# One copy of the attention bias lines in DRAM, laid out mirrored and read with reversed columns

## Chip, cores and metric

One Trainium2 chip, all 8 cores, one program on each. The time is device microseconds of the slowest core. Three timed runs of the kernel before gave 276.94, 277.35 and 279.07 us, median 277.35.

## What is computed

One decoder block over a sequence of 2048 tokens with 1024 channels. From one normalised projection of the input come two groups of heads: sliding-window attention with 8 heads (2 key/value heads of 64 columns), and a gated linear attention with 4 heads. Their gated outputs are joined, projected by w_out, added to the input and normalised.

The change touches only the attention bias. Queries come in blocks of 128 and see the keys of their own and the block before, 256 columns:

```python
dist = qi[:, None] + BLOCK - ci[None, :]          # qi: 0..127, ci: 0..255
in_window = (dist >= 0) & (dist < WINDOW)         # WINDOW = 128
bias = rel_bias[t5_causal_bucket(dist)]           # one value of 32 per distance and head
scores = where(mask, scores + bias, NEG_INF)
```

The bias of a head thus depends on `dist` alone: its 128 x 256 tile is one line of values, shifted by one column from row to row.

## The kernel before, in words

Each core owns 256 tokens, as two blocks of 128. **First stage ("prefix"):** every core goes over all tokens before its own to build the state of the linear attention: 8 turns (q = 0 to 7) of two 128-token tiles each. In a turn TensorE computes keys and gate ranks (L1465), transposes them (L1475), computes gates (L1484), suffix sums (L1493 to L1503) and the state product (L1519, 48 matmuls a turn). In turns 6 and 7 there are no more tiles to project, and the first projection of the own tokens (`kvqg`, L1541) fills the gaps. **Second stage:** the projections of the own tokens (v, q, z_a, z_g, out), with scores, softmax, linear attention and output between them. Matmul operands are split in a high and a low part: ScalarE writes the high part (`split_hi`, L414 for weights), VectorE the low part (`split_lo`, L424).

Nearly all DMAs are issued by SP, in one order written out by hand. Weights come in pieces of 512 KB (two of eight row slices of a group, `load_w`, L464) into two slots of `w_raw`; a piece is issued when VectorE has finished the low part of the piece two before it. Input tiles come as `xt` (L442) and `x` (L455) in the same way. ScalarE and VectorE also have written-out orders: in turn 6 they split two weight pieces (`PIECES[6]`) before they copy the transposed gate ranks `r_t`, for which TensorE's gate matmuls (L1484) wait. ScalarE squares an x tile between the two.

**The bias line.** `line` is an SBUF tile of 8 heads x 384 columns, filled with -1e30 by VectorE; GpSimd then writes the 32 buckets of the 128 allowed distances into it, eight a turn in turns 0 to 3 (`bucket_runs`, L614). In turn 4, behind the x loads of that turn, SP waits for `line_set` and stores the line to DRAM (L510), each head 128 times, as (8, 128, 384). The next DMA on SP is the weight piece of turn 5. After the prefix SP issues eight loads (`load_bias`, L518), one for a head: partition p reads 256 columns from copy p, starting at column 127 - p, so that the shift is done by the address. GpSimd then adds `pen` to the columns of the block before (L661; `pen` is -1e30 on the first core, which has no block before, and 0 elsewhere), VectorE adds the tile to the scores out of PSUM (L1241, `bias_max`, four pairs of heads for each block), and for the second block SP reloads those columns without `pen` (`bias_again`, 8 loads of 64 KB).

The lines that the steps of the prediction touch:

```python
                        sp.wait_ge(line_set, 2 + len(runs))
                        sp.dma_start(line_dram.ap(), line[:].unsqueeze(1).to_broadcast((AH, P, 3 * P)))\
                          .then_inc(line_stored, 16)
```

Of the kernel before, what the change touches and what calls it, by code (L numbers as in the profile page):

```python
# [20 lines left out]
F32 = mybir.dt.float32  # L21
F32R = mybir.dt.float32r
BF16 = mybir.dt.bfloat16
ALU = mybir.AluOpType
# [3 lines left out]
P = 128  # L28
# [10 lines left out]
AH, AKV, AD = 8, 2, 64  # L39
# [33 lines left out]
def bucket(n):  # L73

    exact = NUM_BUCKETS // 2
    if n < exact:
        return n
    large = exact + int(np.log(n / exact) / np.log(MAX_DISTANCE / exact) * (NUM_BUCKETS - exact))
    return min(large, NUM_BUCKETS - 1)


def bucket_runs():

    runs = []
    for j in range(P, 2 * P):
        b = bucket(2 * P - 1 - j)
        if runs and runs[-1][2] == b:
            runs[-1][1] = j + 1
        else:
            runs.append([j, j + 1, b])  # L90
    return runs
# [15 lines left out]

def hybrid_block(nc, xt, x, halo, w_kr, w_groups, norm_gain, w_gate_up, b_gate, rel_bias, sinks, gla_norm_gain,
                 final_norm_gain, out):
    line_dram = nc.dram_tensor("bias_lines", (AH, P, 3 * P), F32)  # L110
    runs = bucket_runs()

    with ExitStack() as ctx:
        def sb(name, shape, dt=F32, scope=ctx):
            return scope.enter_context(nc.sbuf_tensor(name, shape, dt))
# [4 lines left out]
        def sem(name):  # L120
            return ctx.enter_context(nc.semaphore(name))
# [7 lines left out]
        pen = sb("pen", [P, 1])  # L129
# [39 lines left out]
        with ExitStack() as scope:  # L169
            def s1(name, shape, dt=F32):  # L170
                return sb(name, shape, dt, scope)
# [27 lines left out]
            line = s1("line", [AH, 3 * P])  # L199
# [4 lines left out]
        with ExitStack() as scope:  # L204
            def s2(name, shape, dt=F32, at=scope):
                return sb(name, shape, dt, at)
# [21 lines left out]
            bias = s2("bias", [P, AH, 2 * P])  # L228
# [32 lines left out]
        line_stored = sem("line_stored")  # L261
        bias_loaded = sem("bias_loaded")
# [32 lines left out]
        sc_drained = [sem(f"sc_drained{i}") for i in range(2)]  # L295
# [25 lines left out]
        def wait_tp_data(eng, use):  # L321
            eng.wait_ge(tp_filled, TP_ORDER.index(use) + 1)
# [113 lines left out]
        with nc.Block() as block:  # L436
            @block.sync
            def _(sp):
                def load_xt(i):
                    if i >= 3:  # L440
                        sp.wait_ge(xt_lo, i - 2)
                    sp.dma_start(xt_raw[:, i % 3], xt[i // 2, :, i % 2]).then_inc(xt_loaded[i % 3], 16)  # L442
# [5 lines left out]
                def load_x(i):  # L448
                    if i in (2, 3):
                        sp.wait_ge(w_lo, split_count(G_KR, 2 * i + 1))  # L450
                    if i >= 4:
                        sp.wait_ge(ss_ready, i - 3)
                    if i >= 6:
                        sp.wait_ge(x_lo, i - 5)
                    sp.dma_start(x_raw[:, i % 4], x[i // 2, :, i % 2]).then_inc(x_loaded[i % 4], 16)  # L455
# [36 lines left out]
                for q in range(PAIRS):  # L492
                    if 2 * q + 6 < STEPS:
                        load_xt(2 * q + 6)
                    if q == 0:
                        load_x(4)
                        load_x(5)
                    if q == 0:
                        load_xt(7)
                    for g, kt in LOADS[q]:  # L500
                        load_w(g, kt)
                    if q >= 1 and 2 * q + 7 < STEPS:
                        load_xt(2 * q + 7)
                    if q >= 1 and 2 * q + 4 < STEPS:
                        load_x(2 * q + 4)
                        load_x(2 * q + 5)
                    if q == 4:

                        sp.wait_ge(line_set, 2 + len(runs))
                        sp.dma_start(line_dram.ap(), line[:].unsqueeze(1).to_broadcast((AH, P, 3 * P)))\  # L510
                          .then_inc(line_stored, 16)
                for kt in range(0, KT, 2):
                    load_w(G_Q, kt)
                sp.wait_ge(line_stored, 16)
                prefix_done(sp)

                def load_bias(h, cols, loaded):
                    sp.dma_start(bias[:, h, 0:cols],  # L518
                                 bass.AP(line_dram, h * P * 3 * P + P - 1, [[3 * P - 1, P], [1, cols]]))\
                      .then_inc(loaded, 16)  # L520

                for h in range(AH):
                    load_bias(h, 2 * P, bias_loaded)
                for kt in range(0, KT, 2):
                    load_w(G_ZA, kt)
                load_w(G_ZG, 0)
# [5 lines left out]
                for h in range(AH):  # L532
                    load_bias(h, P, bias_again)
# [16 lines left out]
            def _(pool):  # L550
# [101 lines left out]
                def gla_z(t):  # L652
# [5 lines left out]

                pool.wait_ge(bias_loaded, 16 * AH)

                nc.gpsimd.tensor_scalar(bias[:, :, 0:P], bias[:, :, 0:P], pen[:, 0:1], None, ALU.add)\  # L661
                    .then_inc(bias_ready, 1)
                gate_over_sum(0)
                mask_scores(0)
# [345 lines left out]
            def _(dve):  # L1010
# [217 lines left out]
                def bias_max(t, h0):  # L1228

                    if h0 == 0:  # L1230
                        if t == 0:
                            dve.wait_ge(bias_ready, 1)
                            dve.wait_ge(nsink_set, 1)
                        else:
                            dve.wait_ge(bias_again, 16 * AH)
                            for j in range(4):
                                wait_tp_data(dve, f"pT0.{j}")
                    for b in range(2):
                        h = h0 + 2 * b
                        dve.wait_ge(sc_filled, 4 * t + h // 2 + 1)  # L1240
                        nc.vector.tensor_tensor(probs[:, h:h + 2, :], sc[b].rearrange("p (h c) -> p h c", h=2),  # L1241
                                                bias[:, h:h + 2, :], ALU.add).then_inc(sc_drained[b], 1)
                    for b in range(2):
                        h = h0 + 2 * b
                        dve.wait_ge(sc_drained[b], 2 * t + h0 // 4 + 1)
                        nc.vector.tensor_reduce(mx[:, t, h:h + 2], probs[:, h:h + 2, :], mybir.AxisListType.X,
                                                ALU.max).then_inc(mx_ready, 1)
                    dve.wait_ge(mx_ready, 4 * t + h0 // 2 + 2)
                    nc.vector.scalar_tensor_tensor(out=nmx[:, t, h0:h0 + 4], in0=mx[:, t, h0:h0 + 4], scalar=-1.0,
                                                   in1=nsink[:, h0:h0 + 4], op0=ALU.mult, op1=ALU.min)\  # L1250
                        .then_inc(nmx_ready, 1)
                    if h0:
                        dve.wait_ge(nmx_ready, 2 * t + 2)
                        nc.vector.tensor_tensor(sinkd[:, t], sink[:], nmx[:, t], ALU.add).then_inc(sinkd_ready, 1)
# [135 lines left out]
                queries_lo(0)  # L1390
                split_lo(dve, G_ZA, range(HALF + 2, KT))
                bias_max(0, 0)
                split_lo(dve, G_ZG, range(2))
                bias_max(0, 4)
                qk_out(0)
                queries_lo(1)
# [475 lines left out]
```

## Time and profile before

| | before |
|---|---|
| median of 3 runs (lowest, highest) | 277.35 us (276.94, 279.07) |
| profiled execution: span of the slowest core (core 1) | 275.1 us |
| spans of the 8 cores in it | 269.4 to 275.1 us |
| TensorE matmul busy | 227.7 us, 83% of the span |
| VectorE, ScalarE, GpSimd busy | 170.8, 148.5, 79.3 us |
| DMA | 38.71 MB, mean 141 GB/s |

For the profiled execution there is no time but its span. Times in the trace count from the start of the span of core 1. A granted clock of 1.00 is 2.4 GHz of TensorE, 0.50 is 1.2 GHz. An idle time in square brackets names what ended it. "DMA share" is the mean busy share of the core's 16 DMA engines.

### The profile page before, as it was taken

The numbers are of one execution on the slowest core, as the hardware profiler recorded it, in microseconds if no ns is written. First come the engines' busy times: TensorE is split into PE (matmuls) and PEld (weight loads), VectorE is DVE, ScalarE is ACT, GpSimd is POOL, SyncE is SP. The second block draws the span as 40 slices with busy tenths as digits, with TensorE's granted clock in tenths as the row PEclk, the third lists the DMA queues.
The fourth block names the chain that finished last, engine by engine and source line by source line (L and its number), as shares of the span: only waits on it lengthen the run. The fifth ranks groups of instructions, "written<-read, shape, count | busy, mean of one in ns | idle before, by whom it ended". The sixth has DMA issues, their size and how long they took to land.

```text
span 275.1 us, 4959 instructions; the slowest of 8 cores (269.4 to 275.1 us)
## 1 busy us (share of the span) xinstructions
PE 227.7 (83%) x1424; PEld 201.1 (73%) x1424; DVE 170.8 (62%) x290; ACT 148.5 (54%) x297; POOL 79.3 (29%) x140
## 2 busy tenths in 40 slices
PE   4695967898989999800399999989999999999990
PEld 4684966797978899800398899867998676788890
DVE  0642557869696989600478785454999766576423
ACT  3644754677483858100556445166694987467221
POOL 3012256949476535200152000030000124231101
PEclk9899799999999999975579999999999999999996
DMA  5989687474747445664500424755364250558011
GB/s 89 286 207 239 217 251 263 107 274 102 210 156 226 152 113 88 118 96 71 204 4 5 150 39 139 177 179 157 89 163 135 76 152 4 150 119 262 6 76 76
DMA packets 15823, 38.71 MB, mean 141 GB/s; under 512 B 3203, under 2 KB 7094, under 8 KB 15670
## 3 DMA queue, kind: packets, MB, share of 16 engines
q1 hardware_dynamic: 15798, 38.41, 51.0%
q8 instruction: 12, 0.20, 0.3%
q14 instruction: 13, 0.11, 0.1%
HBM read 35.78 MB, written 2.62 MB: 140 GB/s over the span
## 4 chain that ended last, share of the span: by engine, by line
PE 52%; DMA 20%; POOL 8%; SPq 6%; issue 5%; DVE 4%; ACT 3%; POOLq 0%; DVEq 0%; ACTq 0%
PE acc L1541 26%; DMA w_raw<-w_groups 11%; PE m_bank L1519 8%; DMA xt_raw<-xt 8%; POOL line L614 3%; PE m_bank L1585 2%; PE m_bank L1568 2%; SPq L455 2%; PE m_bank L1655 1%; PE sfx L1674 1%; PE m_bank L1635 1%; PE m_bank L1634 1%; POOL tot L600 1%; PE sfx L1703 1%; PE acc L1703 1%
## 5 line engine op out<-in xcount | busy, mean ns | idle before, releaser
L1541 PE MATMUL acc<-w_slot,xt_own 128*128 128x512 f32 x240 | 59.1, 397 | 1.2 <-ACT vb L939 1.2
L1541 PEld LDWEIGHTS acc<-w_slot,xt_own 128*128 128x128 f32 x240 | 44.0, 189 | 11.4 <-issue 2.5
L1519 PE MATMUL m_bank<-kw_s,x_s 128*128 128x256 f32 x336 | 46.1, 294 | 3.3 <-DVE kw_s L1113 3.2
L1519 PEld LDWEIGHTS m_bank<-kw_s,x_s 128*128 128x128 f32 x336 | 43.6, 201 | 4.8 <-issue 4.7
L414 ACT ACTIVATE w_slot<-w_raw,gain_col 128x512 fp32r<-128x512 f32 x40 | 26.4, 719 | 37.6 <-DMA w_raw<-w_groups 37.6
L424 DVE SCALAR_TENSOR_TENSOR w_slot<-w_raw,gain_col,w_slot 128x512 fp32r<-128x512 f32 x40 | 28.0, 745 | 30.1 <-ACT w_slot L414 30.0
L1465 PE MATMUL acc<-wkr,xt_s 128*128 128x272 f32 x240 | 33.2, 291 | 3.6 <-DVE xt_s L1022 2.8
L1465 PEld LDWEIGHTS acc<-wkr,xt_s 128*128 128x128 f32 x240 | 31.0, 188 | 4.8 <-issue 4.7
L573 POOL TENSOR_SCALAR ms<-ss 128x1 f32<-128x1 f32 x16 | 3.9, 243 | 74.4 <-ACT junk L711 74.1
L1484 PE MATMUL g_bank<-up_s,r_t 128*128 128x256 f32 x14 | 3.4, 327 | 21.3 <-DVE r_t L1153 21.3
L1022 DVE TENSOR_TENSOR xt_s<-xt_raw,xt_s 128x1024 fp32r<-128x1024 f32 x13 | 16.6, 1281 | 5.9 <-ACT xt_s L698 5.6
L1042 DVE TENSOR_TENSOR x_s<-x_raw,x_s 128x1024 fp32r<-128x1024 f32 x14 | 19.4, 1386 | 0.5
L711 ACT ACTIVATE junk<-x_raw 128x1024 bf16<-128x1024 f32 x16 | 16.8, 1050 | 3.6 <-DMA x_raw<-x 3.6
L1484 PEld LDWEIGHTS g_bank<-up_s,r_t 128*128 128x128 f32 x14 | 2.3, 206 | 22.0 <-issue 22.0
L1541 PE MATMUL acc<-w_slot,mix_t 128*128 128x512 f32 x72 | 17.1, 395 | 0.0
L614 POOL TENSOR_SCALAR line<-zline,rel_t 8x1 f32<-8x1 f32 (+11 forms) x32 | 16.4, 541 | 0.0
L1541 PEld LDWEIGHTS acc<-w_slot,mix_t 128*128 128x128 f32 x72 | 13.5, 188 | 3.1
L698 ACT ACTIVATE xt_s<-xt_raw 128x1024 fp32r<-128x1024 f32 x11 | 11.6, 1051 | 6.1 <-DMA xt_raw<-xt 6.1
L1465 PE MATMUL m_bank<-wkr,xt_s 128*128 128x272 f32 x72 | 11.3, 317 | 1.7 <-DVE xt_s L1022 1.7
L639 POOL TENSOR_TENSOR gate_s<-z_s,rden 128x512 f32<-128x512 f32 x2 | 2.4, 1197 | 35.7 <-ACT z_s L881 35.7
L576 POOL TENSOR_TENSOR rstd<-ms,neg_half 128x1 f32<-128x1 f32 x16 | 11.4, 713 | 2.7 <-POOL ms L573 0.5
L1465 PEld LDWEIGHTS m_bank<-wkr,xt_s 128*128 128x128 f32 x72 | 10.6, 214 | 1.9 <-issue 1.9
(204 smaller groups left out, 404.5 us busy)
## 6 DMA issues: line engine op xcount, KB each, us to landing
w_raw<-w_groups SPq DMA_DIRECT2D x28, 512.0 KB, 4.7
x_raw<-x SPq DMA_DIRECT2D x16, 512.0 KB, 7.1
xt_raw<-xt SPq DMA_DIRECT2D x14, 512.0 KB, 7.8
bias_lines<-line SPq DMA_DIRECT2D x1, 1536.0 KB
xt_raw<-xt SPq DMA_DIRECT2D x4, 256.0 KB, 6.6
bias<-bias_lines SPq DMA_DIRECT2D x8, 128.0 KB, 3.2
y<-x SPq DMA_DIRECT2D x1, 1024.0 KB, 8.6
out<-probs_t SPq DMA_DIRECT2D x2, 320.0 KB, 2.2
```

The costliest lines, as they stand in the source:

```text
L414: nc.scalar.activation(w_home(g)[:, 0, kt, :], w_raw_at(g, kt), ACT.Copy, scale=w_gain(g, kt)).then_inc(w_hi, 1)
L424: nc.vector.scalar_tensor_tensor(out=w_home(g)[:, 1, kt, :], in0=w_raw_at(g, kt), scalar=w_gain(g, kt), in1=w_home(g)[:, 0, kt, :].bitcast ...
L576: nc.gpsimd.tensor_tensor(rstd[:, cols], ms[:, cols], neg_half[:, 0:1], ALU.pow)\
L614: nc.gpsimd.tensor_scalar(line[:, a:b], zline[:, 0:b - a], rel_t[:, k:k + 1], None, ALU.add).then_inc(line_set, 1)
L698: nc.scalar.activation(xt_split(i)[:, 0], xt_raw[:, i % 3], ACT.Copy).then_inc(xt_hi, 1)
L711: nc.scalar.activation(junk[:], x_raw[:, i % 4, :], ACT.Square, accum_out=ss[:, i:i + 1]).then_inc(ss_ready, 1)
L1022: nc.vector.tensor_tensor(xt_split(i)[:, 1], xt_raw[:, i % 3], xt_split(i)[:, 0].bitcast(F32), ALU.subtract).then_inc(xt_lo, 1)
L1042: nc.vector.tensor_tensor(x_s[:, i % 2, 1, :], x_raw[:, i % 4, :], x_s[:, i % 2, 0, :].bitcast(F32), ALU.subtract).then_inc(x_lo, 1)
L1465: last = nc.tensor.matmul(dst, src[:, a, kt, :], wkr[:, w, kt, :], start=(kt == 0 and n == 0), stop=(kt == KT - 1 and n == 2))
L1484: last = nc.tensor.matmul(g_bank[:, n * 2 * P:(n + 1) * 2 * P], a, b, start=True, stop=True)
L1519: last = nc.tensor.matmul(m_bank[kt // 2][:, kt % 2 * GKW:kt % 2 * GKW + GKW], x_s[:, s, a, kt * P:(kt + 1) * P], kw_s[:, w, s, :], start= ...
L1541: last = nc.tensor.matmul(acc[b][:, :], src, w_home(g)[:, w, kt, :], start=(kt == 0 and n == 0), stop=(kt == KT - 1 and n == 2))
```

## The change

The DRAM tensor of the lines becomes (8, 384): each head once. The line itself is laid out mirrored (`bucket_runs`): column j in 127 to 254 now holds the bias of distance j - 127. Partition p of head h reads 256 columns from column p, so column c of the tile holds what column 255 - c held before. VectorE reads the tile backwards (`::-1`), `pen` is added to the other half of the columns, and the reload for the second block takes that half.

```diff
-    for j in range(P, 2 * P):
-        b = bucket(2 * P - 1 - j)
+    for j in range(P - 1, 2 * P - 1):
+        b = bucket(j - (P - 1))
...
-    line_dram = nc.dram_tensor("bias_lines", (AH, P, 3 * P), F32)
+    line_dram = nc.dram_tensor("bias_lines", (AH, 3 * P), F32)
...
-                        sp.dma_start(line_dram.ap(), line[:].unsqueeze(1).to_broadcast((AH, P, 3 * P)))\
-                          .then_inc(line_stored, 16)
+                        sp.dma_start(line_dram.ap(), line[:]).then_inc(line_stored, 16)
...
-                def load_bias(h, cols, loaded):
-                    sp.dma_start(bias[:, h, 0:cols],
-                                 bass.AP(line_dram, h * P * 3 * P + P - 1, [[3 * P - 1, P], [1, cols]]))\
+                def load_bias(h, first, loaded):
+
+                    sp.dma_start(bias[:, h, first:2 * P],
+                                 bass.AP(line_dram, h * 3 * P + first, [[1, P], [1, 2 * P - first]]))\
                       .then_inc(loaded, 16)
...
-                    load_bias(h, 2 * P, bias_loaded)
+                    load_bias(h, 0, bias_loaded)
...
-                nc.gpsimd.tensor_scalar(bias[:, :, 0:P], bias[:, :, 0:P], pen[:, 0:1], None, ALU.add)\
+                nc.gpsimd.tensor_scalar(bias[:, :, P:2 * P], bias[:, :, P:2 * P], pen[:, 0:1], None, ALU.add)\
...
                         nc.vector.tensor_tensor(probs[:, h:h + 2, :], sc[b].rearrange("p (h c) -> p h c", h=2),
-                                                bias[:, h:h + 2, :], ALU.add).then_inc(sc_drained[b], 1)
+                                                bias[:, h:h + 2, ::-1], ALU.add).then_inc(sc_drained[b], 1)
```

## Rows read from the trace of the kernel before

**Rows 1.** The page: its head, and the chain by line with shares of the span.

```profile
span 275.1 us, 4959 instructions; the slowest of 8 cores (269.4 to 275.1 us)
...
PE acc L1541 26%; DMA w_raw<-w_groups 11%; PE m_bank L1519 8%; DMA xt_raw<-xt 8%; POOL line L614 3%; PE m_bank L1585 2%; PE m_bank L1568 2%; SPq L455 2%; PE m_bank L1655 1%; PE sfx L1674 1%; PE m_bank L1635 1%; PE m_bank L1634 1%; POOL tot L600 1%; PE sfx L1703 1%; PE acc L1703 1%
```

**Rows 2.** The chain in order of time: start us, us, what.

```profile
100.35 31.55 DMA w_raw<-w_groups
```

**Rows 3.** Timeline of SP, 96 to 131: start us, us, what.

```profile
96.96 0.80 SPq L510 DMA_DIRECT2D bias_lines<-line  x1
100.35 6.55 SPq L464 DMA_DIRECT2D w_raw<-w_groups  x1
107.06 7.67 SPq L455 DMA_DIRECT2D x_raw<-x  x2
114.83 3.85 SPq L464 DMA_DIRECT2D w_raw<-w_groups  x1
```

**Rows 4.** Stretches: length, busy PE, PEld, DVE, ACT, POOL, PEclk, DMA share, GB/s.

```profile
101.00:107.00 6.00, 6.00 (x51) 6.00 (x51) 5.19 (x8) 4.79 (x9) 0.78 (x3) 1.00 0.47 52
...
117.00:130.00 13.00, 0.00 (x0) 0.00 (x0) 0.00 (x0) 0.00 (x0) 0.00 (x0) 0.64 0.53 76
...
135.40:141.00 5.60, 5.59 (x26) 5.60 (x27) 3.42 (x6) 3.26 (x6) 0.75 (x4) 0.50 0.30 94
```

**Rows 5.** Timeline of TensorE, 96 to 150, turns 5 and 6.

```profile
100.38 0.38 PE L1475 MATMUL g_bank<-ident,r_s 128*128 128x128 f32 x2
...
102.02 0.41 PE L1484 MATMUL g_bank<-up_s,r_t 128*128 128x256 f32 x2
102.27 3.04 PE L1519 MATMUL m_bank<-kw_s,x_s 128*128 128x256 f32 x24
...
114.62 0.38 PE L1475 MATMUL g_bank<-ident,r_s 128*128 128x128 f32 x2
114.76 1.68 PE L1519 MATMUL m_bank<-kw_s,x_s 128*128 128x256 f32 x12
135.41 0.77 PE L1484 MATMUL g_bank<-up_s,r_t 128*128 128x256 f32 x2 [18.98 <-DVE r_t L1153]
135.97 5.29 PE L1519 MATMUL m_bank<-kw_s,x_s 128*128 128x256 f32 x24
```

**Rows 6.** Timeline of TensorE on core 5, the gates of turn 6.

```profile
133.51 0.77 PE L1484 MATMUL g_bank<-up_s,r_t 128*128 128x256 f32 x2 [20.61 <-DVE r_t L1153]
```

**Rows 7.** Timelines of ScalarE and VectorE, first weight piece of turn 6.

```profile
109.81 1.33 ACT L414 ACTIVATE w_slot<-w_raw,gain_col 128x512 fp32r<-128x512 f32 x2
...
113.12 1.40 DVE L424 SCALAR_TENSOR_TENSOR w_slot<-w_raw,gain_col,w_slot 128x512 fp32r<-128x512 f32 x2
```

**Rows 8.** Line 614 on GpSimd: ns min/median/max, first and last start.

```profile
L614 POOL TENSOR_SCALAR line<-zline,rel_t x32: 272/318/1361, 36.2 to 85.8; 8x1 f32<-8x1 f32 x16, 8x3 f32<-8x3 f32 x3, 8x10 f32<-8x10 f32 x2, 8x6 f32<-8x6 f32 x2
```

**Rows 9.** Timeline of SP, 165 to 222, the bias loads.

```profile
170.28 4.55 SPq L518 DMA_DIRECT2D bias<-bias_lines  x8
...
199.09 4.02 SPq L518 DMA_DIRECT2D bias<-bias_lines  x8
```

**Rows 10.** Timeline of GpSimd, 150 to 222, pen.

```profile
178.20 2.88 POOL L661 TENSOR_SCALAR bias<-bias,pen 128x1024 f32<-128x1024 f32 x1 [31.31 <-DMA bias<-bias_lines]
```

**Rows 11.** Timeline of TensorE, 176 to 222.

```profile
183.15 5.71 PE L1541 MATMUL acc<-w_slot,xt_own 128*128 128x512 f32 x24 [1.25 <-ACT vb L939]
...
195.70 1.12 PE L1655 MATMUL m_bank<-k2t,q2t 128*128 128x256 f32 x8
```

**Rows 12.** Timeline of VectorE, 176 to 222.

```profile
193.71 1.29 DVE L1241 TENSOR_TENSOR probs<-m_bank,bias 128x512 f32<-128x512 f32 x2
...
208.96 1.28 DVE L1241 TENSOR_TENSOR probs<-m_bank,bias 128x512 f32<-128x512 f32 x2
...
220.13 1.13 DVE L1283 TENSOR_TENSOR gate_s<-gate_s,e_z 128x512 f32<-128x512 f32 x1
```

**Rows 13.** A stretch while y and gain_row are loaded, columns as in rows 4.

```profile
250.00:252.00 2.00, 2.00 (x10) 1.62 (x9) 1.14 (x2) 1.91 (x5) 0.08 (x1) 1.00 0.90 326
```

## The prediction

> **What bounds the kernel now.** I began with the page: a span of 275.1 us, and a chain in which TensorE's projections come first and DMA of weight pieces second, with 11% [rows 1]. Eleven per cent is 30 us, and a TensorE-bound kernel should not have that. The chain in order of time shows where it sits: it is a single piece, one weight load of 512 KB that is issued at 100.35 and lands 31.55 us later [rows 2]. The list of DMA instructions on SP shows what stands ahead of it in the queue: at 96.96 the store of the bias lines, and behind the store three issues that themselves take 6.55, 7.67 (for two) and 3.85 us [rows 3]. So SP is held back by full queues.
>
> The store writes 8 x 128 x 384 x 4 = 1,572,864 bytes. While nothing else is served, from 101 to 107, the DMA engines are busy for 0.47 of their time and move 52 GB/s; from 117 to 130 it is still 0.53, and TensorE, VectorE, ScalarE and GpSimd do nothing at all [rows 4]. Half of the engines carry the store alone, 1.573 MB at 52 GB/s take 30 us, and 96.96 + 0.8 + 30 is 128; the weight load has half of its packets behind it and lands at 131.9. That is how I read the stall. TensorE's timeline gives its size: the gate matmuls (L1484) of turn 6 start at 135.41 after 18.98 us of idle time [rows 5]. On core 5 the same idle time is 20.61 us [rows 6], so core 1 is no exception.
>
> **The store (forecast: the stall goes).** The new store writes 8 rows of 1536 bytes, 12 KB, 1/128 of the bytes; at the rate of the old one that is 0.24 us. The weight load at 100.35 then meets free engines and lands well before ScalarE comes to it at about 111. The SP issues of 6.55, 7.67 and 3.85 us shrink too, but what is issued behind them waits for VectorE anyway: the second x load for a low part of turn 5, the next weight piece for the low part that starts at 113.12 and takes 1.40 us [rows 7], which is 114.5 against 114.83 now. They start almost when they do now.
>
> What is late next? In turn 6 ScalarE splits two weight pieces; it begins at 109.81 and the first takes 1.33 us; VectorE begins with the low parts at 113.12, 1.40 us for a piece [rows 7]. Two pieces on VectorE end at 113.12 + 2.8 = 115.9. ScalarE is done with its second at 112.5 and squares one x tile of 1024 columns, as many as a weight piece has, so 1.33 us again by estimate: it is free before TensorE's transposes (L1475) start at 114.62. In turn 5 the gates came 102.02 - 100.38 = 1.64 us after the transposes' start [rows 5], which gives 116.3 here; VectorE's two pieces and its short part of r_t put it at about 116.5. TensorE's state product before them ends at 114.76 + 1.68 = 116.44 [rows 5]. So of the 18.98 us about 0.1 stays, and 135.41 - 116.5 = **18.9 us** go.
>
> **The clock after the stall.** From 135.4 to 141 the granted clock is 0.50, which is 1.2 GHz, against 1.00 (2.4 GHz) from 101 to 107 [rows 4]. The same work shows it: from the gates to the end of the 24 state-product matmuls took 102.27 + 3.04 - 102.02 = 3.29 us in turn 5 and 135.97 + 5.29 - 135.41 = 5.85 us in turn 6 [rows 5]. Without idle time ahead of them there is no reason for the low clock: **2.56 us** go as well. Turn 6 then has 2.56 us less cover for the log-sigmoid chain on ScalarE and VectorE; turn 5 ran at full clock with the same chain, and no idle time stands before its gates [rows 5], so I take nothing for it.
>
> **The order of the 32 adds that fill the line (GpSimd, L614)** is mirrored: the 16 one-column adds come first. The number of adds is the same, and one takes 272 to 1361 ns, median 318, with widths from 1 to 15 in both ends of that [rows 8]. They are on the chain in turns 2 and 3 (3% in [rows 1], some 8 us). Eight narrow ones replaced by eight wide ones in turn 3 could cost or give 8 x 0.05 = 0.4 us; I take 0 and keep 0.4 on both sides.
>
> **The bias loads** keep their count, their 1 KB (later 512-byte) rows and their place on SP; only the addresses change: a partition reads one element further than its neighbour, so all 128 read the same 1.5 KB where they had 196 KB. They matter more than they seem. The eight issues run from 170.28 to 174.83 [rows 9] and GpSimd starts on the loaded tile at 178.20 [rows 10], so the batch takes 7.9 us; the weight pieces of the next group queue behind it, ScalarE splits them ahead of its next copy, and TensorE waits 1.25 us for that copy at 183.15 [rows 11]. Any delay of the batch goes there one for one. The second batch starts at 199.09 [rows 9]; if it also lands 3.4 us after its last issue (203.1), it is there at 206.5 and VectorE wants it at 208.96 [rows 12]: 2.5 us of cover. No row has 128 reads of one spot with 1 KB rows. The nearest is the load of gain_row, one 4 KB row read into 128 partitions, queued behind the load of y: in the stretch in which both are served the engines move 326 GB/s [rows 13], no less than elsewhere. So I take 0. On the good side at most the 1.25 us of waiting could go.
>
> The Trainium skill ("DMA: Bandwidth & Descriptors", section "Latency and other measured facts") speaks against this edit: it reports that copies whose partitions step through HBM with some large row pitches run at half rate, 103 instead of 207 GB/s, perhaps because they meet in one channel. [...] By that rule the sum would be that of the third rival below.
>
> **The reversed operand.** VectorE adds the bias tile with its columns read backwards, eight times, 1.28 or 1.29 us for two [rows 12], so 0.64 each. No operand with a negative step is in the trace. The nearest row is another add-like operation of 512 columns with permuted blocks, L1283, 1.13 us [rows 12]: 0.49 more, eight times 3.9 us. At worst all of it reaches TensorE, since the score banks are free only 0.7 us before TensorE wants them (193.71 + 1.29 = 195.0 against 195.70 in [rows 11]). Columns read backwards are still neighbours, as they are in the plain form, so I take 0; ends 0 and 3.9. The Trainium skill ("SBUF — State Buffer", on 16-byte cachelines) has four fp32 values in a line at full rate in sequence, which would give the same 0; no run here shows it for a negative step. Adding pen to the other half of the tile is the same 128 x 1024 operation, 2.88 us [rows 10], under the same cover.
>
> **Sum.** 18.9 + 2.56 = 21.5, rounded down to 21.4 us for the few tenths that such gaps leave, off the profiled execution: 275.1 - 21.4 = 253.7 us of span. For that execution only the span is shown; the median of the three timed runs is 277.35, 2.25 above it, and I leave this difference as it is: 277.35 - 21.4 = **256.0 us**, a gain of 7.7%. Low end: 0.4 from the adds, 1.25 from the wait at 183.15 and 0.4 for the scatter of the fast runs below the median, 253.9. High end of this case: 0.4 and 3.9, 260.2.
>
> **Rivals.**
> 1. *Another wait takes the place of the stall.* VectorE and ScalarE could be late in turns 6 and 7 once TensorE no longer idles, or the reversed operand is dear and reaches TensorE. For it: the margin that I found for the gates of turn 6 is nothing (116.5 against 116.44). Against it: turn 5 has nearly this pattern and its gates follow the state product without idle time [rows 5]. It would leave 2 to 4 us, 258 to 260.
> 2. *The store is not what blocks.* The stall could come from HBM being busy with all eight cores, or from the x loads of the same stretch, and stay. Then the time is 277. Against it: 0.47 of the engines at 52 GB/s while the kernel reaches 326 elsewhere [rows 4, 13].
> 3. *Bias reads of one spot are slow.* If they take n times as long, TensorE loses 7.9(n-1) at 183 and 7.4(n-1) - 2.5 at 209. For n = 2 (the rule above) that is 7.9 + 4.9 = 12.8, and the time 256.0 + 12.8 = 268.8, still faster than before.
> 4. *The same with n = 3, the one that ends slower:* 15.8 + 12.3 = 28.1, time 284. The gain is gone from n = 2.56, (21.4 + 2.5)/15.3, and the loss passes 1% from n = 2.75. The gain_row stretch speaks against it.
>
> **How the numbers follow.** Forecast 0.83, rival 1 0.07, rival 2 0.03, rival 3 0.05, rival 4 0.02. The range 253.9 to 260.2 holds the forecast and rival 1, 0.90 by these cases, less what I may have mis-sized. One per cent, 2.8 us, is about what a measurement of this kernel can tell from no change: faster by more 0.95, within it 0.03, slower by more 0.02.
>
> **What would show it.** Right: the store's successor on SP is issued in under 1 us and its weight load lands in about 5 us; TensorE has no idle gap over 1 us between 97 and 125; the granted clock stays at 1.00 there; everything after the gates of turn 6 is the old timeline, 21 us earlier, with a bias batch of about 8 us and L1241 at 0.64 to 0.68 us. Wrong: a weight load of over 10 us in that stretch (rival 2), L1241 over 1 us (rival 1), over 12 us from the first bias issue to the add of pen, with a gap in TensorE after it (rivals 3 and 4).

## The result, and the profile after

The changed kernel takes **259.93 us** (median of 4 runs, 258.84 to 261.69) against 277.14 for the kernel before in the same series; the ratio is 0.939, with an interval of 0.934 to 0.944. It is faster, by 17.2 us. The forecast was 256.0, a gain of 21.4: the direction and the main step hold, and a fifth of the gain, 4 us, is missing. (The chip has a second state, in which the cores of one die run longer at a lower granted clock; times, ratios and readings of the runs below are those of undisturbed executions, and of the undisturbed die where the profiled execution was not one, as in e6 and f3.)

The page of the changed kernel: its head, and the two groups of bias loads (KB each, median us to landing).

```profile
span 260.2 us, 4959 instructions; the slowest of 8 cores (253.2 to 260.2 us)
...
bias<-bias_lines SPq DMA_DIRECT2D x8, 128.0 KB, 4.4
...
bias<-bias_lines SPq DMA_DIRECT2D x8, 64.0 KB, 3.1
```

The slowest core is now core 4. Its SP timeline in the stretch of the old stall, and at the bias loads (start us, us, what):

```profile
97.37 0.29 SPq L510 DMA_DIRECT2D bias_lines<-line  x1
100.77 0.34 SPq L464 DMA_DIRECT2D w_raw<-w_groups  x1
105.67 5.85 SPq L455 DMA_DIRECT2D x_raw<-x  x2
115.02 30.31 SPq L464 DMA_DIRECT2D w_raw<-w_groups  x6
...
150.25 4.41 SPq L518 DMA_DIRECT2D bias<-bias_lines  x8
```

Against [rows 3] the weight piece behind the store is issued in 0.34 us instead of 6.55. (The 5.85 and 30.31 us are merged lines: several issues with SP's waits for VectorE between them.) TensorE's timeline of the same core, from turn 5 to the projection q0:

```profile
102.44 0.41 PE L1484 MATMUL g_bank<-up_s,r_t 128*128 128x256 f32 x2
...
115.17 1.67 PE L1519 MATMUL m_bank<-kw_s,x_s 128*128 128x256 f32 x12
116.85 0.47 PE L1484 MATMUL g_bank<-up_s,r_t 128*128 128x256 f32 x2
117.16 3.04 PE L1519 MATMUL m_bank<-kw_s,x_s 128*128 128x256 f32 x24
...
128.13 1.67 PE L1519 MATMUL m_bank<-kw_s,x_s 128*128 128x256 f32 x12 [1.17 <-DVE kw_s L1113]
...
144.25 5.92 PE L1519 MATMUL m_bank<-kw_s,x_s 128*128 128x256 f32 x48
...
165.57 8.34 PE L1541 MATMUL acc<-w_slot,xt_own 128*128 128x512 f32 x24 [3.71 <-ACT vb L939]
```

The 18.98 us in front of the gates [rows 5] are gone: they start at 116.85, where the prediction had 116.5 for a core whose turn 5 began 0.42 us earlier. What is new stands in the last line. TensorE waits 3.71 us for `vb` where it waited 1.25 [rows 11], and the 24 matmuls behind the wait take 8.34 us instead of 5.71. The stretches show why they are slow (columns as in [rows 4]):

```profile
162.00:165.50 3.50, 0.00 (x0) 0.00 (x0) 2.02 (x4) 2.84 (x6) 2.35 (x1) 0.84 0.22 89
165.50:170.00 4.50, 4.43 (x11) 3.49 (x12) 2.05 (x4) 2.76 (x5) 0.00 (x0) 0.50 0.65 181
```

TensorE idled until 165.57, and behind that the granted clock is 0.50, 1.2 GHz. The wait comes from ScalarE's queue, and that from DMA (timelines of GpSimd and of ScalarE):

```profile
161.48 2.87 POOL L661 TENSOR_SCALAR bias<-bias,pen 128x1024 f32<-128x1024 f32 x1 [34.95 <-DMA bias<-bias_lines]
...
162.66 1.33 ACT L414 ACTIVATE w_slot<-w_raw,gain_col 128x512 fp32r<-128x512 f32 x2 [10.10 <-DMA w_raw<-w_groups]
...
164.64 0.69 ACT L939 ACTIVATE vb<-acc,rstd 128x512 f32<-128x512 f32 x1
```

The batch of eight bias loads takes 161.48 - 150.25 = 11.2 us where it took 7.9 [rows 9, 10]. The first piece of z_a is queued behind it, ScalarE stands 10.1 us in front of that piece (7.17 us before), and `vb` comes behind it in ScalarE's queue. All cores show it. From the first bias issue to the add of pen they took 6.6 to 8.9 us before (mean 7.9) and 9.5 to 11.7 now (mean 11.0). Seven of eight cores now run q0 in 7.0 to 8.5 us; before, seven of eight ran it in 5.7. The one exception now, core 5, waited least (2.00 us).

**The ledger**, core 1 before against core 4 after. The profiled execution of the changed kernel is the slowest of its four (261.69 us), so the ledger shows less gain than the medians:

| stretch (starts as in the chain) | before | after | gain |
|---|---|---|---|
| start to gates of turn 5 | 102.02 | 102.44 | -0.42 |
| to gates of turn 6 | 33.39 | 14.41 | 18.98 |
| to the last 48 state matmuls | 29.03 | 27.56 | 1.47 |
| to the start of q0 | 18.71 | 21.16 | -2.45 |
| q0 | 5.71 | 8.35 | -2.64 |
| q0's end to the end of the span | 86.24 | 86.28 | -0.04 |
| sum | 275.1 | 260.2 | 14.9 |

### The profile page after: what moved, and what is told of

The parts are those of the page before. It is cut to its first block, busy times and chain, and to the rows that moved or that the text cites. A ratio compares the mean times of both kernels' runs of the same rounds, so it can differ in the third digit from the quotient of the medians.

```text
span 260.2 us, 4959 instructions; the slowest of 8 cores (253.2 to 260.2 us)
## 1 busy us (share of the span) xinstructions
PE 228.4 (88%) x1424; PEld 201.2 (77%) x1424; DVE 170.6 (66%) x290; ACT 148.5 (57%) x297; POOL 81.3 (31%) x140
## 4 chain that ended last, share of the span: by engine, by line
PE 49%; DMA 14%; POOL 9%; issue 8%; DVE 7%; SPq 7%; ACT 4%; POOLq 0%; ACTq 0%; DVEq 0%
PE acc L1541 23%; PE m_bank L1519 7%; DMA x_raw<-x 6%; DMA xt_raw<-xt 5%; POOL line L614 3%; DMA w_raw<-w_groups 3%; PE acc L1465 2%; PE m_bank L1585 2%; PE m_bank L1568 2%; SPq L518 2%; POOL rstd L576 1%; PE m_bank L1655 1%; PE sfx L1674 1%; ACT junk L711 1%; DVE x_s L1042 1%
## 5 line engine op out<-in xcount | busy, mean ns | idle before, releaser
L1541 PE MATMUL acc<-w_slot,xt_own 128*128 128x512 f32 x240 | 61.7, 410 | 3.7 <-ACT vb L939 3.7
L1541 PEld LDWEIGHTS acc<-w_slot,xt_own 128*128 128x128 f32 x240 | 45.8, 196 | 14.6 <-issue 4.9
L1519 PE MATMUL m_bank<-kw_s,x_s 128*128 128x256 f32 x336 | 43.9, 285 | 4.4 <-DVE kw_s L1113 4.4
L1519 PEld LDWEIGHTS m_bank<-kw_s,x_s 128*128 128x128 f32 x336 | 41.3, 191 | 5.9 <-issue 5.8
L1465 PE MATMUL acc<-wkr,xt_s 128*128 128x272 f32 x240 | 34.5, 299 | 5.2 <-DVE xt_s L1022 4.9
L1465 PEld LDWEIGHTS acc<-wkr,xt_s 128*128 128x128 f32 x240 | 32.3, 196 | 6.2 <-issue 6.1
L1022 DVE TENSOR_TENSOR xt_s<-xt_raw,xt_s 128x1024 fp32r<-128x1024 f32 x13 | 16.6, 1280 | 4.7 <-ACT xt_s L698 4.4
L614 POOL TENSOR_SCALAR line<-zline,rel_t 8x1 f32<-8x1 f32 (+11 forms) x32 | 16.2, 535 | 0.0
L661 POOL TENSOR_SCALAR bias<-bias,pen 128x1024 f32<-128x1024 f32 x1 | 2.9, 2873 | 35.0 <-DMA bias<-bias_lines 35.0
L1465 PE MATMUL m_bank<-wkr,xt_s 128*128 128x272 f32 x72 | 9.9, 292 | 2.1 <-DVE xt_s L1022 2.1
L1465 PE MATMUL acc<-wkr,xt_own 128*128 128x272 f32 x48 | 9.2, 370 | 2.5 <-DVE xt_own L1027 1.8
L1103 DVE TENSOR_TENSOR kx<-kx,e_w 128x256 f32<-128x256 f32 x14 | 8.8, 671 | 3.4 <-ACT e_w L771 3.4
## 6 DMA issues: line engine op xcount, KB each, us to landing
xt_raw<-xt SPq DMA_DIRECT2D x4, 256.0 KB, 7.2
```

What stands on the lines that cost most here:

```text
L614: nc.gpsimd.tensor_scalar(line[:, a:b], zline[:, 0:b - a], rel_t[:, k:k + 1], None, ALU.add).then_inc(line_set, 1)
L1022: nc.vector.tensor_tensor(xt_split(i)[:, 1], xt_raw[:, i % 3], xt_split(i)[:, 0].bitcast(F32), ALU.subtract).then_inc(xt_lo, 1)
L1103: nc.vector.tensor_tensor(keys[:, s], keys[:, s], e_w[:, s], ALU.mult).then_inc(kw_ready, 1)
L1465: last = nc.tensor.matmul(dst, src[:, a, kt, :], wkr[:, w, kt, :], start=(kt == 0 and n == 0), stop=(kt == KT - 1 and n == 2))
L1519: last = nc.tensor.matmul(m_bank[kt // 2][:, kt % 2 * GKW:kt % 2 * GKW + GKW], x_s[:, s, a, kt * P:(kt + 1) * P], kw_s[:, w, s, :], start= ...
L1541: last = nc.tensor.matmul(acc[b][:, :], src, w_home(g)[:, w, kt, :], start=(kt == 0 and n == 0), stop=(kt == KT - 1 and n == 2))
```

## Experiments

The theory after the result (A): the large store alone made the stall; and 128 partitions that read nearly the same 1.5 KB of HBM are slower than 128 that read apart, which costs TensorE a wait and its clock. The rival (B): the batch is longer for what else moves at that time, now that the cores come to it without a stall. In e1, e6, e7, e8, f1 and f2 the bias loads read from the weights, and in e9 from other columns; the bias tile then holds other values than it should, and only the time counts.

### Reads apart again, and the order on SP

**e1_spread**

```diff
-                                 bass.AP(line_dram, h * 3 * P + first, [[1, P], [1, 2 * P - first]]))\
+                                 bass.AP(w_groups.tensor, h * P * 3 * P + P - 1 + first, [[383, P], [1, 2 * P - first]]))\
```

> The changed kernel, but the bias loads read other data with the address pattern of the kernel before (rows 1532 bytes apart, heads 196 KB apart, from the weights, so the bias values are not the reference's). Theory A, reads of one spot are slow: the batch of eight bias loads falls from about 11.0 us (first issue to the add of pen, mean of the cores after the change) back to 7.9 us as before it, TensorE's wait for vb falls from 3.7 to 1.3-2 us, the clock stays at 1.00 behind it (the 24 matmuls of q0 in 5.7 us instead of 8.3), and the time is 254.5 to 256.5 us. Rival B, the batch is longer because of what else moves at that time, now that the cores reach it without the stall: batch about 11 us, time 259 to 261 us.

Measured: 256.61 us, ratio 0.925 (0.916 to 0.933). The batch took 7.7 us on the mean of the cores (6.7 to 8.8), TensorE waited 1.2 to 2.3 us, and seven of eight cores ran q0 in 5.7 us. SP, GpSimd and TensorE on its slowest core:

```profile
149.68 4.58 SPq L518 DMA_DIRECT2D bias<-w_groups  x8
...
157.66 2.88 POOL L661 TENSOR_SCALAR bias<-bias,pen 128x1024 f32<-128x1024 f32 x1 [31.72 <-DMA bias<-w_groups]
...
162.55 5.69 PE L1541 MATMUL acc<-w_slot,xt_own 128*128 128x512 f32 x24 [1.24 <-ACT vb L939]
```

8.0 us, 1.24 us and 24 matmuls in 5.69 us, as in the kernel before. With other addresses alone the long batch is gone, so theory B falls as the whole cause. The median came out 0.1 us above the range that I gave, the mechanism as expected.

**e2_za_first**

```diff
+                load_w(G_ZA, 0)
                 sp.wait_ge(line_stored, 16)
                 prefix_done(sp)
...
-                for kt in range(0, KT, 2):
+                for kt in range(2, KT, 2):
                     load_w(G_ZA, kt)
```

> The changed kernel with one load moved: the first weight piece of z_a is issued ahead of the eight bias loads (and ahead of SP's wait for the end of the prefix) instead of behind them. Theory A: what the slow bias batch costs is only that this piece lands late and holds up ScalarE's queue ahead of vb; with the piece ahead, TensorE's wait for vb is under 0.5 us, the clock does not fall, the bias tile comes some 2 us later and nobody waits for it; time 253.5 to 255.5 us. Rival: the bias tile itself or the second batch of bias loads is what delays TensorE: time 258 us or more, with a wait at the scores.

Measured: **253.68 us**, ratio 0.914 (0.908 to 0.920), the fastest of all and better than the changed kernel by 6 us. SP, ScalarE and TensorE on its slowest core:

```profile
span 252.5 us, 4959 instructions; the slowest of 8 cores (247.7 to 252.5 us)
...
149.18 4.73 SPq L519 DMA_DIRECT2D bias<-bias_lines  x8
...
152.31 1.34 ACT L414 ACTIVATE w_slot<-w_raw,gain_col 128x512 fp32r<-128x512 f32 x2 [0.72 <-DMA w_raw<-w_groups]
155.21 0.60 ACT L950 ACTIVATE k2t<-sfx 128x512 fp32r<-128x512 f32 x1 [1.56 <-PE sfx L1574]
...
155.97 0.69 ACT L940 ACTIVATE vb<-acc,rstd 128x512 f32<-128x512 f32 x1
...
155.09 11.16 PE L1542 MATMUL acc<-w_slot,xt_own 128*128 128x512 f32 x48
```

ScalarE now waits for TensorE's transposes (1.56 us) instead of the reverse, `vb` is drained in time, and on all eight cores v0 (the projection before q0) and q0 run as one block of 48 matmuls without a gap. The bias batch is still slow (10.4 us on the mean), and nobody waits for it: the bias tile has slack, the weight piece had none. The moved line also removes the 1.25 us that the kernel before lost there. It was tried on the changed kernel only.

### The store alone

Each of these kernels is the changed one plus a store of 1.57 MB (once 0.79 MB) to a scratch tensor, issued right behind the small store.

**e3_store128**

```diff
+                        sp.dma_start(scratch.ap(), line[:].unsqueeze(1).to_broadcast((AH, P, 3 * P)))\
+                          .then_inc(scratch_stored, 16)
```

> The changed kernel plus a second store to a scratch tensor right behind the small one: 128 copies of each head's line, 1.57 MB, the very store of the kernel before. Reads stay as changed. Theory A: the store alone is the stall; the weight piece behind it lands after some 31 us, TensorE idles 19 to 20 us at the gates of turn 6, and the time is 259.9 + 19 + 1.5 (clock) = 278 to 282 us, above the kernel before, since the slow reads are kept. Rival (the stall also needed the other parts): below 275 us.

Measured: 279.99 us, ratio 1.012 (1.008 to 1.016), within the range expected from the store alone. The stall is back, a little smaller than forecast in itself (15.2 to 17.8 us at the gates on the eight cores, and 2.4 to 3.5 us more of idle time at the state product, which the profile puts down to issue). The chain, and TensorE, on the slowest core:

```profile
96.91 33.64 DMA w_raw<-w_groups
...
134.00 0.77 PE L1489 MATMUL g_bank<-up_s,r_t 128*128 128x256 f32 x2 [17.84 <-DVE r_t L1158]
```

**e4_store16eng**: as many bytes in rows of the same length, from 128 partitions. Its source, like that of e10, e11 and g1 below, is `xt_own`, another SBUF tile than `line`.

```diff
+                        sp.dma_start(scratch.ap()[:, :, 0:3 * P], xt_own[:].bitcast(F32).rearrange("p a b k c -> p (a b k c)")[:, 0:8 * 3 * P]
+                                     .rearrange("p (h c) -> p h c", h=8)).then_inc(scratch_stored, 16)
```

> The changed kernel plus a scratch store of the same 1.57 MB in the same rows of 1536 bytes, but from 128 partitions (of another tile), so that the outermost dimension is 128 instead of 8. Theory A, the eight rows of the source confine the store to 8 of 16 DMA engines: here it runs on 16, is done in some 15 us, the weight piece lands 12 to 17 us after its issue, TensorE idles 0 to 5 us, time 260 to 265 us. Rival C, the store is bound by HBM's writes at about 52 GB/s whatever the engines: stall and time as with the store of 128 copies, 278 us.

Measured: 258.23 us, ratio 0.930 (0.924 to 0.936): no slower than the changed kernel, no idle time at the gates on any core. So 1.57 MB written to HBM at this place cost nothing. I had expected 15 us for the store; the page has it landed 11.2 us after its issue, though the weight piece was moved in the same time (KB, us to landing):

```profile
scratch<-xt_own SPq DMA_DIRECT2D x1, 1536.0 KB, 11.2
```

Twice the engines alone would halve the 30 us, so the next four kernels ask what else sets the rate.

**e5_store64**: 64 copies of each line, `to_broadcast((AH, P // 2, 3 * P))`.

> The changed kernel plus a scratch store of 64 copies of each line, 0.79 MB from the same 8 partitions: half of the store of 128 copies. Theory A, a store of 8 rows runs at a fixed 50 GB/s or so: 15 to 16 us, the weight piece behind it lands 16 to 17 us after its issue, ScalarE wants it after 11, TensorE idles 3 to 5 us, time 262 to 267 us. So half the bytes cost far less than half of the 20 us. Rival: the time lost is in proportion to the bytes, 270 us.

Measured: 264.53 us, ratio 0.963 (0.949 to 0.978); 3.5 to 4.6 us of idle time at the gates. Half the store costs a quarter of the stall, because ScalarE comes to the weight piece some 11 us after its issue: a store is paid for only from where it makes the piece later than that (16.7 us in the chain below).

**e10_rows16apart**: 128 copies of each of 8 rows; the source is `xt_own[0:P:16]`. **e11_rows16**: 64 copies of each of 16 rows, `xt_own[0:16]`.

> The changed kernel plus a scratch store of 1.57 MB as 8 rows x 128 copies, but the 8 source partitions are 0, 16, 32, ... 112 of another tile. Theory A1 (8 engines, and each one slow because all read from neighbouring partitions of SBUF): done much sooner, the weight piece lands within 17 us, time 259 to 265 us. Theory A2 (8 engines, and each slow for 1.5 KB rows to HBM, wherever they come from): as with the line tile, 278 to 282 us.

> The changed kernel plus a scratch store of 1.57 MB as 16 rows x 64 copies from the neighbouring partitions 0 to 15 of another tile. Theory A2 (the number of rows sets the number of engines, and each has its rate): 16 engines, 15 us, weight piece lands 16 to 19 us after its issue, time 260 to 267 us. Theory A1 (neighbouring partitions share what limits): 30 us as before, time 275 to 282 us, with a DMA share near 1 in the stretch.

Measured: 264.29 us (ratio 0.964, 0.952 to 0.977; idle 3.9 to 5.8 us at the gates) and 263.40 us (ratio 0.959, 0.950 to 0.968; idle 2.3 to 3.8 us). Both halve the store's time. e10 came out as A1 had it (the neighbouring partitions are what is slow) and e11 as A2 had it (16 rows, 16 engines), so neither was the whole of it.

**g1_rows4apart**: 8 rows again, source `xt_own[0:32:4]`.

> The changed kernel plus a scratch store of 1.57 MB as 8 rows x 128 copies; the source partitions are 0, 4, 8, ... 28 of another tile. The stores so far moved 49 GB/s from 8 neighbouring partitions (8 engines busy), 112 GB/s from 8 partitions 16 apart (8 engines), 114 GB/s from 16 neighbouring ones (16 engines, 0.9 busy) and about 300 GB/s from 128. Theory P: the source's ports into SBUF limit, and the number of ports goes by the Trainium skill's map (SBUF - State Buffer, DMA port map): neighbours 0 to 7 are on 2 ports, 0, 16, ... 112 on 4, 0 to 15 on 4, and 0, 4, ... 28 on 8. So 8 engines move 180 GB/s or more here, the store is done in 9 us, TensorE does not idle at the gates of turn 6, time 258 to 262 us. Rival Q: 8 engines reach 112 GB/s at most (14 each), whatever the partitions, once they don't neighbour: 14 us, TensorE idles 4 to 5 us, 264 us.

Measured: 258.90 us, ratio 0.933 (0.925 to 0.941), no idle time at the gates on any core. The chains of e5 and e10 with the landing of the weight piece:

```profile
99.70 16.69 DMA w_raw<-w_groups
```

```profile
97.71 17.61 DMA w_raw<-w_groups
```

And the stretches, one kernel to a fence: e3, e10, e11 and g1 while the store is nearly alone in the queues, and e4.

```profile
98.00:103.00 5.00, 5.00 (x44) 5.00 (x43) 4.64 (x7) 3.94 (x7) 0.37 (x2) 1.00 0.47 50
```

```profile
99.00:101.00 2.00, 2.00 (x19) 2.00 (x18) 1.97 (x4) 1.24 (x3) 0.00 (x0) 1.00 0.50 111
```

```profile
98.00:100.00 2.00, 2.00 (x20) 2.00 (x19) 1.08 (x3) 0.58 (x2) 0.00 (x0) 1.00 0.90 118
```

```profile
98.00:100.00 2.00, 2.00 (x19) 2.00 (x18) 0.85 (x3) 0.38 (x1) 0.00 (x0) 1.00 0.48 181
```

```profile
94.50:101.50 7.00, 6.53 (x55) 6.33 (x54) 5.75 (x11) 3.52 (x7) 1.37 (x3) 1.00 1.05 295
```

The last two columns are what to read:

| source partitions | rows | DMA share | GB/s |
|---|---|---|---|
| 0 to 7 (e3, and the kernel before) | 8 | 0.47 | 50 |
| 0, 16, ... 112 (e10) | 8 | 0.50 | 111 |
| 0 to 15 (e11) | 16 | 0.90 | 118 |
| 0, 4, ... 28 (g1) | 8 | 0.48 | 181 |
| all 128 (e4) | 128 | 1.05 | 295, with other loads |

The e4 row is not the store's own rate, as the recorded expectation of g1 takes it: 7 us at 295 GB/s are 2.1 MB, and the store has 1.57. Over its 11.2 us to landing its mean is 140 GB/s, by estimate. The number of rows sets how many engines work: 8 rows keep half of them busy in three kernels, 16 rows nearly all. This is what the Trainium skill states ("DMA: Bandwidth & Descriptors", section "Why a DMA increments its semaphore by 16 and not by 1": the slowest dimension decides how many engines take part); the trace agrees with 0.47 to 0.50 against 0.90. But the rate goes by which partitions are read: with 8 rows it runs from 50 to 181 GB/s, and with 16 neighbouring rows it is that of 8 rows 16 apart. For this the Trainium skill has a map ("SBUF — State Buffer", section "Door 1: The DMA port swizzle"): four neighbouring partitions share a port, the four that lie 32 further in the same half of 64 share it too, the upper half has ports of its own, and a port carries 27.2 GB/s. By it the five sources reach 2, 4, 4, 8 and 16 ports, an estimate of 54, 109, 109, 218 and 435 GB/s. The trace agrees for the first three (50, 111, 118) and stays below for g1 (181); what limits there is open. For e4 it decides nothing, as its 295 GB/s are not the store's own.

### How slow are reads of one spot

**e6_pitch1**, **e7_pitch16**, **e8_pitch64**: as e1_spread, with other distances between partitions.

```diff
-                                 bass.AP(line_dram, h * 3 * P + first, [[1, P], [1, 2 * P - first]]))\
+                                 bass.AP(w_groups.tensor, h * 3 * P + first, [[1, P], [1, 2 * P - first]]))\
```

In e7 and e8 the first term is `h * P * 3 * P + P - 1` and the partition step 16 and 64.

> The changed kernel, bias loads from the weights (not the reference's values) with the changed address pattern: partitions 4 bytes apart, heads 1536 bytes apart. With e1_spread it differs in the addresses alone. Theory A, one spot is slow whatever lies there: batch 10.5 to 11.5 us on the mean of the cores, TensorE waits 3 to 4 us for vb, about 260 us. Rival D, the small tensor that was just written is slow, not the pattern: batch 8 us, about 256 us.

> As e6_pitch1, but partitions 64 bytes apart, heads 196 KB apart: 128 rows of 1 KB over 9 KB, still overlapping 16-fold. Theory A (many reads at once of the same short stretch of HBM): in between, 9 to 11 us on the mean of the cores. Rival E, what is slow is the 4-byte step itself or more than 100 reads of one row: 8 us as with 1532 bytes.

> As e7_pitch16 with partitions 256 bytes apart: the rows of 1 KB overlap 4-fold over 33 KB. Theory A: near 8 us again, since neighbours in time no longer meet. If it is still 10 us or more, overlap as such is slow and not the small stretch.

**e9_before_pitch1**: the kernel before with this one edit.

```diff
-                                 bass.AP(line_dram, h * P * 3 * P + P - 1, [[3 * P - 1, P], [1, cols]]))\
+                                 bass.AP(line_dram, h * P * 3 * P + P - 1, [[1, P], [1, cols]]))\
```

> The kernel before with one part of the change alone: the bias loads step 4 bytes from partition to partition (so the bias tile holds other values than it should); 128 copies are still written and the heads lie 196 KB apart. Theory A: the store's stall of 19 to 20 us stays, the batch grows from 7.9 to about 11 us, TensorE's wait for vb to 3-4 us with a slower clock behind it, and the time to 279.5 to 282 us. Rival B (the pattern doesn't matter): 277 us. If heads 196 KB apart are enough to spread the reads, also 277.

**f1_p1_h192k**, **f2_p1_h196k**: as e6_pitch1 with `h * P * 3 * P` and `h * (P * 3 * P + 1024)` in place of `h * 3 * P`. **f3_heads4k**: the changed kernel with `line_dram` of (8, 1024), of which each head uses 384.

> The changed kernel, bias loads from the weights (not the reference's values): partitions 4 bytes apart as changed, but heads 196,608 bytes apart as in e9_before_pitch1. Theory F: what slows the reads is that many of them meet in one part of the HBM; heads 192 KiB apart meet too, so that all 1024 rows fall on one spot, while heads 1.5 KB apart share them out a little. Batch 14 to 17 us on the mean of the cores (15.3 in e9), TensorE waits 6 to 10 us for vb, 264 to 268 us. Rival G: the 15.3 us of e9 came from the store of 128 copies ahead of it (the data just written): batch 9 to 11 us here, 257 to 260 us.

> As f1_p1_h192k with the heads 4096 bytes further apart, 200,704 bytes. Theory F with parts that take turns at short distances: batch 8 to 11 us. If the distance between heads doesn't matter (or they are far apart anyway): as f1.

> The changed kernel with the lines of the heads 4096 bytes apart in DRAM instead of 1536; everything it computes is as in the changed kernel. Theory F: the eight hot spots lie apart, batch 8 to 10 us instead of 11, 256 to 259 us. If one head's 128 reads are slow by themselves: as the changed kernel, 11 us and 260 us.

Measured (batch: from the first bias issue to the add of pen, by core):

| kernel | partitions apart | heads apart | batch us, mean (range) | wait for vb us | time us |
|---|---|---|---|---|---|
| before | 1532 B | 192 KiB | 7.9 (6.6 to 8.9) | 1.3 to 2.1 | 277.14 |
| e1 | 1532 B | 192 KiB | 7.7 (6.7 to 8.8) | 1.2 to 2.3 | 256.61 |
| e8 | 256 B | 192 KiB | 7.9 (6.4 to 9.1) | 1.4 to 2.4 | 256.69 |
| e7 | 64 B | 192 KiB | 7.7 (6.7 to 9.6) | 1.0 to 2.2 | 257.41 |
| after | 4 B | 1.5 KB | 11.0 (9.5 to 11.7) | 2.0 to 5.8 | 259.93 |
| e6, cores 4 to 7 | 4 B | 1.5 KB | 9.0 (8.5 to 9.5) | 1.3 to 2.5 | 259.76 |
| f2 | 4 B | 196 KiB | 9.7 (8.9 to 11.1) | 1.8 to 3.6 | 257.62 |
| f1 | 4 B | 192 KiB | 13.8 (11.5 to 16.9) | 4.0 to 9.4 | 262.14 |
| e9 | 4 B | 192 KiB | 15.3 (12.8 to 18.3) | 5.6 to 10.8 | 287.25 |
| f3, cores 0 to 3 | 4 B | 4 KiB | 15.0 (12.9 to 16.6) | 6.5 to 9.6 | 269.4 |

e9's ratio is 1.035 (1.029 to 1.042), f3's 0.977 (0.968 to 0.985); the times of e6, e7, e8, f1 and f2 are single executions, f3's is the median of two, and each batch comes from one trace. In the seven other kernels that keep the changed kernel's reads (e2, e3, e4, e5, e10, e11, g1) the batch means lie between 8.8 and 10.4 us, so the 11.0 of the changed kernel is at the upper end, and e6's 9.0 does not tell the small tensor from the weights. What moves the batch between 8.8 and 11.0 us with the same reads is open. e4 and g1, whose extra stores cost nothing, took 258.23 and 258.90 us with the changed reads, so the reads cost the kernel some 1.6 to 3.3 us against e1's 256.61, by estimate. SP and TensorE of e9 on its slowest core, and TensorE of f3 on core 2:

```profile
167.90 10.84 SPq L518 DMA_DIRECT2D bias<-bias_lines  x8
...
190.33 7.88 PE L1541 MATMUL acc<-w_slot,xt_own 128*128 128x512 f32 x24 [10.81 <-ACT vb L939]
```

```profile
167.56 8.43 PE L1541 MATMUL acc<-w_slot,xt_own 128*128 128x512 f32 x24 [9.55 <-ACT vb L939]
```

What follows. A step of 4 bytes is slower than one of 64 bytes or more in every kernel that has it; at 64 bytes, with 16 rows over each byte, nothing of it is left (e7), so overlap as such is not what costs, against my expectation of a value in between. Put alone on the kernel before, the step costs 10 us (e9) where I had given 2.5 to 5. The distance between heads matters by itself: 4 KiB more turn 13.8 into 9.7 us (f1, f2). That would fit reads that meet in one part of the HBM, but no run shows it, and the simple form of that theory failed its test: heads 4 KiB apart were to be better than 1.5 KB and were among the worst (f3, 15.0 us). Which addresses meet stays open, as does the difference between e9 and f1 (the store ahead of it, or the place of the tensor).

## Why the prediction came out as it did

**The store: right in effect, half right in cause.** 18.9 us were forecast for the stall and 18.98 measured, with the successor issued in 0.34 us and the gates at 116.85 against 116.5. That half of the engines carried the store is borne out by the DMA shares above (0.47 to 0.50 for 8 rows, 0.90 for 16). That this alone made it slow is not: with the same 8 engines the store ran at 111 and 181 GB/s from other partitions, and with g1 there is no stall at all. The prediction took 52 GB/s as what half of the engines move; the kernels with other source partitions show that it is the rate of eight neighbouring ones, 50 GB/s in e3.

**The clock after the stall: right, and its cover wrong.** From the gates to the end of the 24 matmuls it took 117.16 + 3.04 - 116.85 = 3.35 us against 5.85, so 2.50 of 2.56 us came. But the sentence "I take nothing for it" failed: with full speed TensorE is ahead of the key chain in turn 7's first product and waits 1.17 us for kw_s. In the kernel before, with the slow clock of turn 6 [rows 4, 5], core 1 did not wait there. 1.0 us went there (1.47 instead of 2.5 in the ledger). All eight cores show a wait of 1.2 us there after the change; before, four had none and four 0.5 to 0.9 us.

**The order of the adds: right.** L614 after the change:

```profile
L614 POOL TENSOR_SCALAR line<-zline,rel_t x32: 273/326/1364, 34.5 to 86.2; 8x1 f32<-8x1 f32 x16, 8x3 f32<-8x3 f32 x3, 8x4 f32<-8x4 f32 x2, 8x6 f32<-8x6 f32 x2
```

273, 326 and 1364 ns against 272, 318 and 1361 [rows 8].

**The bias loads: wrong, and this is the step that failed.** "So I take 0" rested on the load of gain_row, where one row is read into 128 partitions at 326 GB/s with others [rows 13]. That stretch held the load of y as well, and the rows of gain_row are 4 KB; it showed nothing about 1 KB rows 4 bytes apart. The third rival had the place, and the mechanism in part: what is slow is the 4-byte step, since reads that overlap 16-fold at 64 bytes took the 7.7 us of separate ones (e7). With n = 11.0/7.9 = 1.4 it gives 7.9 x 0.4 = 3.2 us at the wait for vb, and 2.45 were measured. Its sign, a batch of over 12 us, did not show; 11.2 us were enough. What no rival had is the price of such a wait on TensorE's clock, another 2.64 us in q0, more than the wait's growth itself. The second batch cost nothing that shows: from the end of q0 to the end of the span it is 86.24 against 86.28 us. With the reads apart and all else as changed the time is 256.61 us (e1), 0.6 from the forecast of 256.0, so that 3.3 of the missing 4 us came back; against e4 (258.23) it is 1.6. The rule of the Trainium skill on row pitches ("DMA: Bandwidth & Descriptors", section "Latency and other measured facts") halves the rate and would have given 268.8; measured is 1.4, not 2, and none of its own pitches was tried here. Between 0 and the third rival the prediction had no step of its own, and its price of 0 rested on a row of another address pattern.

**The reversed operand: right.** VectorE after the change:

```profile
194.02 1.28 DVE L1241 TENSOR_TENSOR probs<-m_bank,bias 128x512 f32<-128x512 f32 x2
```

1.28 us for two, as in [rows 12]; over all eight 680 ns in the median, 682 before. The upper end of 3.9 us, from a permuted operation, was not needed. That end alone stretched the range to 260.2. The measured 259.93 lies just below it, and the ratio on the forecast's own base, 0.939 x 277.35 = 260.4, just above; either way, that the end came so close is luck, as it was put there for another reason.

In sum: 21.4 forecast; 1.0 us to kw_s, 2.45 and 2.64 to the bias batch and the clock behind it, and 0.4 to the later start of the core that is slowest now make 14.9 between the two profiled executions. Between the medians it is 17.2; the profiled execution of the changed kernel lies 1.8 us above its median.

## What to carry to other kernels

When a store has few source partitions, ask where they lie before asking how many bytes it has: one copy instead of 128 was right, but a store of 1.57 MB from 8 partitions four apart left no stall either (g1). The kernel before with such a store was not run. In a queue that runs in order, put the load that an in-order engine stands in front of ahead of the batch that has slack: one moved line (e2_za_first) took 6 us off the changed kernel. Price a wait of TensorE like that for vb twice, once for itself and once for the clock behind it (2.45 and 2.64 us here), and check a transfer at new addresses against a row with the same address pattern, or leave both ends in the range.

## What I had not expected of the hardware

- 128 reads of 1 KB, 4 bytes apart, took 9 to 15 us in batches of eight where reads 64 bytes or more apart took 7.7 to 7.9, and the distance between the eight loads of a batch changed it by almost half (9.7 and 13.8 us for 196 and 192 KiB).
- A store from 8 neighbouring partitions ran at 50 GB/s, from 8 partitions four apart at 181 GB/s, with the same half of the engines busy (0.47 and 0.48).
- A wait of TensorE of 2.0 to 2.4 us left the matmuls behind it at 5.7 us on some cores and at 7.3 us on others (5.73 after 2.00 in the changed kernel's core 5, 7.36 after 2.10 in core 7 of the kernel before). Over all runs the length of the wait does not order them: 7.33 us after 1.86 in core 2 of e3, and 5.70 after 3.26 in core 6 of e5.
